# Decaying the recurrent state in two parts: the old state on GpSimd ahead of time, the new product on VectorE

## What was changed

The old state is multiplied by the chunk's decay on GpSimd as soon as that old state is there, into a tile of its own. When the product is there, VectorE computes product x decay + decayed state, in two instructions, one for each pair of heads, since the decay is a scalar per partition that differs between them. TensorE's wait ahead of `turn` is now for the new state in place of the sum.

```diff
-        grown = per_half("state_before_decay", [P, 2, N])
+        decayed = per_half("decayed_state", [P, 2, N])
...
 def turn(h, f):                                  # TensorE
-                need(pe, grown_ready[h], 2 * upto(f - 1))
+                need(pe, state_ready[h], 2 * upto(f - 1))
...
 k in (3, 5)                                      # GpSimd
-                        pool.wait_ge(grown_ready[h], n + 1)
-                        pool.tensor_tensor(state[h][:, :, :], grown[h][:, :, :], kept.decays[:, 2 * h:2 * h + 2, n:n + 1].broadcast_to([P, 2, N]), ALU.mult).then_inc(state_ready[h], 1)
+                        need(pool, state_ready[h], n)
+                        pool.tensor_tensor(decayed[h][:, :, :], state[h][:, :, :], kept.decays[:, 2 * h:2 * h + 2, n:n + 1].broadcast_to([P, 2, N]), ALU.mult).then_inc(decayed_ready[h], 1)
...
 def grow_states(both):                           # VectorE
                         dve.wait_ge(kb_done[h], n + 1)
-                        if n:
-                            dve.wait_ge(state_ready[h], n)
-                        else:
-                            dve.wait_ge(zeroed, 1)
-                        dve.tensor_tensor(grown[h][:, :, :], bank[h][:, 0, at:at + 2 * N].rearrange("p (q v) -> p q v", q=2), state[h][:, :, :], ALU.add).then_inc(grown_ready[h], 1)
+                        dve.wait_ge(decayed_ready[h], n + 1)
+                        for q in range(2):
+                            last = dve.scalar_tensor_tensor(state[h][:, q, :], bank[h][:, 0, at + q * N:at + (q + 1) * N], kept.decays[:, 2 * h + q, n:n + 1], decayed[h][:, q, :], ALU.mult, ALU.add)
+                        last.then_inc(state_ready[h], 1)
```

More of the change, by code:

```diff
@@ L1111, in mix_heads @@
          tg_done, tg_copied, wt_done, wt_copied, level_x, level_x_copied, level_sum, level_added,
-         ws_done, u_ready, r_copied, kb_done, grown_ready, state_ready, o_ready, stats, averaged, rooted, inverted, normed,
+         ws_done, u_ready, r_copied, kb_done, decayed_ready, state_ready, o_ready, stats, averaged, rooted, inverted, normed,
          y_turned, y_scaled, bonus_ready, y_summed, y_gated) = [sems(n) for n in (
@@ L1115, in mix_heads @@
             "tg_done", "tg_copied", "wt_done", "wt_copied", "level_x", "level_x_copied", "level_sum", "level_added",
-            "ws_done", "u_ready", "r_copied", "kb_done", "grown_ready", "state_ready", "o_ready", "stats", "averaged", "rooted", "inverted", "normed",
+            "ws_done", "u_ready", "r_copied", "kb_done", "decayed_ready", "state_ready", "o_ready", "stats", "averaged", "rooted", "inverted", "normed",
             "y_turned", "y_scaled", "bonus_ready", "y_summed", "y_gated")]
```

## The computation

```python
def step(state, inp):
    r_t, w_t, k_t, v_t, kk_t, a_t = inp
    sa = jnp.einsum('bhvk,bhk->bhv', state, -kk_t)
    state = (state * w_t[:, :, None, :]
             + sa[..., :, None] * (kk_t * a_t)[..., None, :]
             + v_t[..., :, None] * k_t[..., None, :])
    return state, jnp.einsum('bhvk,bhk->bhv', state, r_t)
```

## Where the time went without the edit

| what | before |
|---|---|
| median of 3 runs | 594.79 us (593.05 to 596.35) |
| the profiled execution | 595.77 us |
| its span on the slowest core | 594.2 us |
| TensorE busy in the span | 550.6 us (93%) |
| VectorE busy | 425.9 us (72%) |
| ScalarE busy | 282.3 us (48%) |
| GpSimd busy | 65.5 us (11%) |
| L1620, VectorE's addition to the state | 32 times, 291 ns median |
| L1577, GpSimd's multiplication by the decay | 32 times, 402 ns median |

### Profiler output for the unedited kernel

How to read it: one execution, slowest core, us unless ns; L and a number is a source line. 1 busy time by engine, 2 the same in 40 slices (tenths; PEclk the granted TensorE clock), 3 DMA queues, 4 the chain that set the end, 5 groups by cost and what they waited for, 6 DMA issues and landing times. The chain is left out here.

```text
span 594.2 us, 13877 instructions; the slowest of 8 cores (586.2 to 594.2 us)
## 1 busy us (share of the span) xinstructions
PE 550.6 (93%) x5904; PEld 427.1 (72%) x5904; DVE 425.9 (72%) x772; ACT 282.3 (48%) x394; POOL 65.5 (11%) x70
## 2 busy tenths in 40 slices
PE   3978999999999999999889998999999879999994
PEld 2878885676768688888667786777765458888873
DVE  1558246789989899997256676666734788999985
ACT  2414155666657642111144443444352585777754
POOL 1003111211112113130001110111110000000000
PEclk9989999999999999999999999999999998999998
DMA  8977611007272547512400433423176799999910
GB/s 236 298 265 156 203 36 38 35 1 201 70 192 75 148 126 202 178 24 48 142 2 4 143 92 127 143 82 104 60 210 228 204 335 345 336 347 343 334 68 36
DMA packets 54382, 92.36 MB, mean 155 GB/s; under 512 B 17008, under 2 KB 37552, under 8 KB 49968
## 3 DMA queue, kind: packets, MB, share of 16 engines
q1 hardware_dynamic: 54032, 90.42, 49.2%
q10 hardware_dynamic: 288, 1.05, 0.7%
HBM read 79.39 MB, written 12.06 MB: 154 GB/s over the span
## 5 line engine op out<-in xcount | busy, mean ns | idle before, releaser
L140 PE MATMUL acc<-h_hi,w_hi 128*128 128x512 f32 x224 | 90.6, 405 | 1.6 <-issue 1.6
L141 PE MATMUL acc<-h_hi,w_lo 128*128 128x512 f32 x224 | 87.5, 391 | 0.0
L142 PE MATMUL acc<-h_lo,w_hi 128*128 128x512 f32 x224 | 87.4, 390 | 0.0
L592 POOL TENSOR_TENSOR w_lo<-w_raw,w_hi 128x1024 fp32r<-128x1024 f32 x17 | 42.4, 2497 | 177.0 <-ACT w_hi L421 177.0
L140 PEld LDWEIGHTS acc<-h_hi,w_hi 128*128 128x128 f32 x224 | 42.0, 188 | 20.2 <-issue 12.2
L142 PEld LDWEIGHTS acc<-h_lo,w_hi 128*128 128x128 f32 x224 | 42.0, 188 | 9.1
L141 PEld LDWEIGHTS acc<-h_hi,w_lo 128*128 128x128 f32 x224 | 42.1, 188 | 7.8
L1926 DVE TENSOR_TENSOR w_lo<-x_then_keys_and_values,w_hi 128x2048 fp32r<-128x2048 f32 x15 | 33.9, 2289 | 4.8 <-ACT w_hi L1802 4.8
L1802 ACT ACTIVATE w_hi<-x_then_keys_and_values 128x2048 fp32r<-128x2048 f32 x15 | 28.7, 1912 | 4.1 <-PE ps_side_then_acc L142 3.2
L1926 DVE TENSOR_TENSOR w_lo<-w_units,w_hi 128x2048 fp32r<-128x2048 f32 x12 | 27.1, 2289 | 1.8 <-ACT w_hi L1802 1.8
L1577 POOL TENSOR_TENSOR state<-state_before_decay,chunk_decays 128x128 f32<-128x128 f32 x32 | 12.9, 402 | 134.2 <-DVE state_before_decay L1620 134.2
(11 more groups left out here) (360 smaller groups left out, 1391.2 us busy)
## 6 DMA issues: line engine op xcount, KB each, us to landing
w_units<-w_units SPq DMA_DIRECT2D x17, 1024.0 KB, 11.8
x_then_keys_and_values<-w_units SPq DMA_DIRECT2D x16, 1024.0 KB, 12.9
w_raw<-w_in SPq DMA_DIRECT2D x23, 512.0 KB, 4.4
rwkv_factors<-bias_then_factors SPq DMA_DIRECT2D x16, 512.0 KB, 6.0
work_then_factors<-rwkv_factors SPq DMA_DIRECT2D x32, 256.0 KB, 3.9
w_units<-w_units SPq DMA_DIRECT2D x8, 512.0 KB, 5.3
x_then_keys_and_values<-w_units SPq DMA_DIRECT2D x8, 512.0 KB, 5.2
bias_then_factors<-w_in SPq DMA_DIRECT2D x7, 512.0 KB, 11.0
```

Of the source, the lines that this page charges most:

```text
L140: pe.matmul(out, a_hi, b_hi, start=first, stop=False)
L141: pe.matmul(out, a_lo, b_hi, start=False, stop=False)
L142: return pe.matmul(out, a_hi, b_lo, start=False, stop=last)
L592: pool.tensor_tensor(w_lo[:, f % RING, :], raw_of(f), w_hi[:, f % RING, :].bitcast(F32), ALU.subtract).then_inc(w_split, 1)
```

## Expected

TensorE, in a fixed order of pieces, was taken to set the middle stage's time. About 2 us at 16 places plus some 0.3 us in the tail gave about +2.3 us on 594.79: 597.0 us, range 594.0 to 600.5.

## On the chip

Change in run time: +0.42%.

| what | before | after |
|---|---|---|
| median of 21 runs | 594.48 us | 596.75 us |
| ratio of the two | | 1.0042, 95% interval 1.0028 to 1.0056 |
| the profiled execution | 595.77 us | 599.42 us |
| its span on the slowest core | 594.2 us (core 7) | 597.8 us (core 0) |
| VectorE busy in the span | 425.9 us | 432.8 us |

The kernel became slower by 0.42%, about 2.5 us (1.7 to 3.3). Three of the 21 runs after, of 621 to 657 us, show a lower granted clock on one die, and the ratio leaves them out. The two profiled spans differ by more; they are one execution each and of different cores, so the interval of the ratio is what counts.

A forecast was written before the change was run, and what follows sets the result against it.

The forecast's parts named there:

- taking GpSimd off the path gives nothing: Middle stage: even in a tight place the state is ready 0.28 us before TensorE's next product, so an earlier state gains nothing.
- the strongest way to the other side: TensorE's short idles are waits for the state, ready 0.14 to 0.31 us earlier 32 times: 590 us; faster by over 0.5%: 0.09.
- The size of VectorE's extra work: Two fused 128x64 operations replace one 290 ns addition: 0.16 to 0.33 us more, 32 times, 5 to 10.6 us of VectorE.
- the extra reaches TensorE once for each half and tile: Middle stage: extra VectorE time, less some slack, delays TensorE 16 times at 0.1 to 0.15 us, about 2 us.
- By the values to TensorE's load, with 0.17 us idle ahead of it: VectorE works without recorded gap from addition at 388.31 to values done at 390.77; TensorE's load needing them starts at 391.10.
- 0.3 us for the last addition, ahead of the output's: The last addition to the state stands ahead of the output's in a tail without cover: some 0.3 us more.

## Review

### Why the prediction was right, and which steps of it were wrong

The main cause: VectorE adds to the state with two fused operations of 128x64 that together take 0.47 us, where one addition of 128x128 took 0.29. A tile has four such additions, at k = 3 and k = 5 (its two chunks) for each half of the heads. In seven of the eight tiles the one of half 0 at k = 3 stands between the two maxima of an attention head, and ScalarE's exponential, for which TensorE stands still, starts 0.2 us later. Half 1's at k = 3 loses 0.04 to 0.08 us in six tiles. A steady tile grew from 17.73 to 17.96 us, and all tiles together make 1.6 us of the 2.5 measured (1.7 to 3.3). With the two operations put into the kernel before, all waits unchanged, the tile took 17.96 us too; with one plain operation of 128x128 in the changed kernel 17.73.

- **That taking GpSimd off the path gives nothing: right.** The prediction read that the state was ready 0.28 us ahead of its use even in a tight place, and took an earlier state for worth nothing. With all of the new order but one plain operation on VectorE (the decay of the product and the sum left out), the state was ready 0.28 us after VectorE's start in place of 0.76, the tile stayed at 17.73 us, and the kernel's ratio to before was 1.0007 (0.9988 to 1.0025). This is also the answer to the strongest way to the other side, 590 us by an earlier state: TensorE's idle times are not waits for the state.
- **The size of VectorE's extra work: right, at its lower bound.** 0.16 to 0.33 us more were forecast for each addition, from a row of 310 ns for one 128x64 operation. Measured were 0.18: each of the two is 0.28 us long, but the second starts 0.19 us behind the first. Recorded lengths overlap, so two of them don't add up to the time that they take from the engine. The groups show 5.9 us more for the 32 additions, where 5 to 10.6 were forecast.
- **That the extra reaches TensorE once for each half and tile, 16 times at 0.1 to 0.15 us, about 2 us: near in sum, wrong in its parts.** Half 0 pays 0.19 us in seven tiles and half 1 0.04 to 0.08 in six, in all 1.6 us. One more such operation at k = 3 of both halves lengthened the steady tile to 18.34 us, 0.19 for each; one more at k = 5 left it at 17.96.
- **By the values to TensorE's load, with 0.17 us idle ahead of it: this step failed.** The prediction saw that VectorE worked without a gap from the addition to the values and that the load came soon after, and took the values for what TensorE waited for. An operation put behind the maximum delayed the values by 0.14 us and left the tile at 17.73 us; one that lasted 0.82 us delayed them by 0.74 and cost 0.48, so they have about 0.26 us of slack. The change delays them by 0.19, so by the way that the prediction named, half 0's place would have lost nothing. That its 0.1 to 0.15 us a place still led to 2.3 us in all, near the 2.5 measured, is luck. A similar operation ahead of the maximum, 0.22 us, cost all of its 0.22. The way goes by the maximum, the exponential and TensorE's transposes of the probabilities, which carried "0.40 <-ACT probabilities" in the trace of before. The 0.17 us at the load are there in both kernels. At half 1's k = 3 no maximum follows. In the kernel with one more operation there TensorE waited 0.3 us for VectorE's masks at all six of these places of one core; that the masks are also the way of the small loss in the changed kernel is argued from it and not shown.
- **0.3 us for the last addition, ahead of the output's: this term was nothing.** The chain does start later. In the timeline of core 0 before, the statistics begin 0.66 us behind the addition and ScalarE's scaling of the turned output 5.63 us behind it; after, 0.84 and 5.63. The other cores agree to 0.01 us:

```profile
449.63 0.29 DVE L1620 TENSOR_TENSOR state_before_decay<-ps_pieces,state 128x128 f32<-128x128 f32 x1 [1.02 <-PE ps_pieces L1299]
...
450.29 0.60 DVE L1656 BATCH_NORM_STATS2 bn_stats<-o 128x6 f32<-128x64 f32 x4
...
455.26 0.81 ACT L1534 ACTIVATE near_bias<-ps_pieces,group_norm_gain_bias 128x128 f32<-128x128 f32 x2 [3.62 <-PE ps_pieces L1258]
```

```profile
456.70 0.47 DVE L1618 SCALAR_TENSOR_TENSOR state<-ps_pieces,chunk_decays,decayed_state 128x64 f32<-128x64 f32 x2 [1.02 <-PE ps_pieces L1299]
...
457.54 0.60 DVE L1655 BATCH_NORM_STATS2 bn_stats<-o 128x6 f32<-128x64 f32 x4
...
462.33 0.81 ACT L1534 ACTIVATE near_bias<-ps_pieces,group_norm_gain_bias 128x128 f32<-128x128 f32 x2 [3.44 <-PE ps_pieces L1258]
```

  VectorE's normalized output is done 3.24 us behind the addition before and 3.42 after, but TensorE begins to load it at 4.50 us in both, at its place in its fixed order. The 0.18 us vanish in the 1.26 us that it had to spare.

Open is where the remaining 0.9 us of the measured middle lie, if they are there at all: the interval begins at 1.7 us, 0.1 above what the tiles explain. The kernel before with only the two operations put in was slower by 0.19% (0.01 to 0.38), 1.1 us, which holds the 1.6 us and does not show the rest.

### What to carry to other kernels

Before work is moved to take an engine off a path, look whether anyone waits at the end of that path; here nobody did, and what was left was the price of the move, one more instruction on the busier engine each time. An engine with a third of its time idle still has places without slack: look at what each instruction stands in front of in the program's order, also if it belongs to other work (here the attention's maximum behind the state's addition). Among several things that an engine could be waiting for, a small dose put behind one and ahead of the other tells them apart, and the length of an undisturbed tile shows it to 0.01 us, where the whole kernel's time over 21 runs is known to 0.14%, 0.8 us. Before a loss per tile is multiplied by the number of tiles, look whether every tile has the place: here seven and six of eight had.

### What the runs showed of the hardware

Dependence on the neighbour: a VectorE operation of 128x64 between tiles in SBUF with two scalars per partition took 310 ns by itself and 0.82 us when GpSimd's addition of 128x256 (0.73 us) started 0.04 us behind it by the records; it ended 0.05 us after GpSimd's. This was so at seven of the eight places of every core; at the eighth, without that addition beside it, the same operation took 0.30 us. A 128x256 multiplication of VectorE that reads one operand from PSUM kept its 0.41 us beside the same GpSimd work (in the kernel before, VectorE from 333.40 and GpSimd from 333.44 us on core 3). The Trainium skill, "SBUF — State Buffer", section "Who interferes with whom", says that a `tensor_scalar` in a two-port mode and a GpSimd instruction exclude one another, the later one being blocked for the whole of the other, and that a VectorE instruction with one SBUF input outside those modes is not touched. The trace agrees with the second, and with the first in that one waited for all of the other; no trace shows the mode. Its recorded starts are the other way round: VectorE's operation is recorded 0.04 us ahead and still was the one that waited.

Fused operations in a row: two of 128x64 took VectorE 0.39 us from the start of the first to the next instruction, one plain addition of 128x128 0.20 us. An instruction with half the elements cost the engine nearly as much as the whole one, 0.19 us against 0.20.
